# Fewer meetings between stages, more raw weight places and quarter columns in the embedding stages, and a norm without GpSimd in the output projections

## The diff under test

- `Phase`: the semaphores of a stage are no longer cleared at its end with a second meeting; the next stage clears them at the head of its block, and one clear and one meeting stand at the program's end.
- `mixer_out`: the norm of a tile is two `scalar_tensor_tensor` passes on VectorE, (y - mean) * gain and then * rstd + shift, which writes the result row; the split of the next stage's first weight row goes to VectorE too, and GpSimd has no work there. The warm-up at the end is 7 or 6 rounds for 20 or 12.
- `gated_embedding`: raw gate weights go through twelve places (the ring's four and eight new ones), so that the first eight half rows that the stage loads wait for no place, where before each waited for a place of four; the second tile of p is loaded and split later. The last tile is made of a half and two quarters of the columns, with the second quarter in the other gate bank; each of the three parts has its own tanh, sums and store. Tile 6's transposes for the next stage stand between the two quarters.

The core of the diff (the other stages only take the new `past` argument and `ph.block()`):

```diff
-    def clear(self):
-        self.nc.clear_and_free_semaphores(self.semaphores)
-        self.nc.all_engine_barrier()
+    def block(self):
+
+        if self.past:
+            self.nc.clear_and_free_semaphores(list(self.past))
+        self.past[:] = self.semaphores
+        return self.enter_context(self.nc.Block())
...
+MORE_RAW = 8
...
             pe.wait_ge(mixed_made, 5)
-            warm_up(pe, c, out[0], 20 if parts else 12)
+            warm_up(pe, c, out[0], 7 if parts else 6)
...
-                if i >= 2:
-
-                    dve.wait_ge(x_made, i - 1)
...
                 step(dve.bn_aggr(moments[:, b], stats[:, b]), var_made)
                 dve.wait_ge(rstd_made, i + 1)
-                step(dve.tensor_scalar(mixed[:, b], mixed[:, b], moments[:, b, 0:1], rstd[:, b:b + 1],
-                                       ALU.subtract, ALU.mult))
                 if i == 0:
                     dve.wait_ge(ln_loaded, 32)
-                step(dve.tensor_tensor(mixed[:, b], mixed[:, b], gain[:], ALU.mult), scaled)
-
-        @block.gpsimd
-        def _(pool):
-            step = Step(pool, pool_step)
-
-            def lead_row():
-                pool.wait_ge(lead_high, 1)
-                step(pool.tensor_tensor(lead_lo[:, 0], ring[:, 0], lead_hi[:, 0].bitcast(F32), ALU.subtract), lead_low)
-
-            if parts:
-                lead_row()
-            pool.wait_ge(ln_loaded, 32)
-            for i in range(NT - 1):
-                pool.wait_ge(scaled, i + 1)
-                step(pool.tensor_tensor(x1[:, turns[i]], mixed[:, i % 2], shift[:], ALU.add), x_made)
-                if i == 4 and not parts:
-                    lead_row()
-
-
-def gated_embedding(nc, c, ring, ahead, after, x1, p_turned, w_gate, w_proj, out_dram, xh, xl, stored, final, ln_g, ln_b, spare, weights, more, p_first, name):
+                step(dve.scalar_tensor_tensor(mixed[:, b], mixed[:, b], moments[:, b, 0:1], gain[:], ALU.subtract, ALU.mult))
+                step(dve.scalar_tensor_tensor(x1[:, t], mixed[:, b], rstd[:, b:b + 1], shift[:], ALU.mult, ALU.add))
+                if i == LEAD_AT:
+                    dve.wait_ge(lead_high, 1)
+                    step(dve.tensor_tensor(lead_lo[:, 0], ring[:, 0], lead_hi[:, 0].bitcast(F32), ALU.subtract), lead_low)
...
+HALVES = (slice(0, HALF), slice(HALF, D))
+LAST_PARTS = (slice(0, HALF), slice(HALF, HALF + HALF // 2), slice(HALF + HALF // 2, D))
+STORES = 16 * (NT - 1 + len(LAST_PARTS))
...
+        raw = [half_rows(ring)[:, n] for n in (2, 3, 0, 1)] + [more_raw[:, n] for n in range(MORE_RAW)]
+        RAW = len(raw)
...
-        FIRST, LOADED = 2, 2
...
-                k, cols = n // 2, slice(n % 2 * HALF, (n % 2 + 1) * HALF)
-                sp.wait_ge(w_low, n - FIRST - RAW + 1)
-                sp.dma_start(w_raw[:, n % RAW], w_gate[(k - KP) * P:(k - KP + 1) * P, cols]).then_inc(w_loaded[n % RAW], 16)
+                k, m, cols = n // 2, n - FIRST, slice(n % 2 * HALF, (n % 2 + 1) * HALF)
+                if m >= RAW:
+                    sp.wait_ge(w_low, m - RAW + 1)
+                sp.dma_start(raw[m % RAW], w_gate[(k - KP) * P:(k - KP + 1) * P, cols]).then_inc(w_loaded[m % RAW], 16)
...
-            load_p(1)
-            for n in range(RAW + LOADED, 2 * KW):
+            for n in range(FIRST + LOADED, 2 * KW):
                 load_w(n)
+                if n == FIRST + LOADED + 1:
+                    load_p(1)
...
-                sp.wait_ge(half_used, 2 * t + 2)
-                sp.dma_start(out_dram[t * P:(t + 1) * P, :], x1[:, t]).then_inc(stored, 16)
+                if t < NT - 1:
+                    sp.wait_ge(half_used, 2 * t + 2)
+                    sp.dma_start(out_dram[t * P:(t + 1) * P, :], x1[:, t]).then_inc(stored, 16)
+            for n, cols in enumerate(LAST_PARTS):
+                sp.wait_ge(half_used, 2 * NT - 1 + n)
+                sp.dma_start(out_dram[(NT - 1) * P:NT * P, cols], x1[:, NT - 1, cols]).then_inc(stored, 16)
...
-                    gates(t, k, (0,) if ends else (0, 1))
+                    if ends:
+                        gates(t, k, LAST_PARTS[0:1], half_made)
+                    else:
+                        gates(t, k)
...
                 if ends:
                     for k in range(KT):
-                        gates(t, k, (1,))
-                        if k == 4:
-                            flip_both("x2", NT - 2)
+                        gates(t, k, LAST_PARTS[1:2], quarter_made)
+                    flip_both("x2", NT - 2)
+                    for k in range(KT):
+                        if k == 0:
+                            pe.wait_ge(tanh_made, 2 * NT - 2)
+                        gates(t, k, LAST_PARTS[2:3], tile=NT % 2)
...
             def sigmoid(t, half):
-                if t == NT - 1 and half == 0:
+                act.wait_ge(gate_made, t + 1)
+                if 2 * t + half:
+
+                    act.wait_ge(half_used, 2 * t + half)
+                step(act.activation(tanh[:], gate[t % 2][:, HALVES[half]], ACT.Tanh, scale=0.5),
+                     tanh_made)
+
+            def last_sigmoid(n):
+
+                t, cols = NT - 1, LAST_PARTS[n]
+                if n == 0:
                     act.wait_ge(half_made, 1)
+                elif n == 1:
+                    act.wait_ge(quarter_made, 1)
                 else:
                     act.wait_ge(gate_made, t + 1)
-                if 2 * t + half:
-
-                    act.wait_ge(half_used, 2 * t + half)
-                step(act.activation(tanh[:], gate[t % 2][:, half * HALF:(half + 1) * HALF], ACT.Tanh, scale=0.5),
-                     tanh_made)
+                act.wait_ge(half_used, 2 * t if n == 0 else 2 * t + 1)
+                step(act.activation(tanh[:, own_part(cols)], gate[NT % 2 if n == 2 else t % 2][:, cols], ACT.Tanh, scale=0.5), tanh_made)
...
-                    if n >= RAW + LOADED:
-                        act.wait_ge(w_loaded[n % RAW], 16 * (n // RAW - (1 if n % RAW < LOADED else 0)))
-                    step(act.activation(part(k, slice(n % 2 * HALF, (n % 2 + 1) * HALF))[0], w_raw[:, n % RAW], ACT.Copy),
+                    m = n - FIRST
+                    if m >= LOADED:
+                        act.wait_ge(w_loaded[m % RAW], 16 * (m // RAW + (0 if m % RAW < LOADED else 1)))
+                    step(act.activation(part(k, slice(n % 2 * HALF, (n % 2 + 1) * HALF))[0], raw[m % RAW], ACT.Copy),
...
-            high_p(1)
             for k in range(KP + 1, KW):
                 high_weights(k)
+                if k == KP + 2:
+                    high_p(1)
...
-            sigmoid(NT - 1, 0)
+            last_sigmoid(0)
             if not last:
                 high_rows()
+            last_sigmoid(1)
             high_parts("x2", NT - 2)
-            sigmoid(NT - 1, 1)
+            last_sigmoid(2)
...
+            def last_add(n):
+                t, cols = NT - 1, LAST_PARTS[n]
+                share = tanh[:, own_part(cols)]
+                dve.wait_ge(proj_made, t + 1)
+                dve.wait_ge(tanh_made, 2 * t + n + 1)
+                step(dve.scalar_tensor_tensor(share, share, 1.0, proj[:, cols], ALU.add, ALU.mult))
+                step(dve.scalar_tensor_tensor(x1[:, t, cols], share, 0.5, x1[:, t, cols], ALU.mult, ALU.add), half_used)
...
 
 
```

More of the change, by code:

```diff
@@ L29, with __init__ @@
 class Phase(ExitStack):
-    def __init__(self, nc, name):
+    def __init__(self, nc, name, past):
         super().__init__()
-        self.nc, self.name, self.semaphores = nc, name, []
-        self.callback(self.clear)
+        self.nc, self.name, self.past, self.semaphores = nc, name, past, []
     def sb(self, name, shape, dtype=F32):
@@ L205 @@
 LEAD_ROWS = 2
+LEAD_AT = 4
+MORE_RAW = 8
 PARTS = 8
@@ L210, with delta_net @@
 OUT_ROWS = tuple(range(10, 26, 2))
-def delta_net(nc, c, ring, turned_input, after, xh, xl, gates, w_in, gate_bias, a_log_dram, conv_w, norm_g, g_rows_dram, weights, qkvz_space, o_t,
+def delta_net(nc, past, c, ring, turned_input, after, xh, xl, gates, w_in, gate_bias, a_log_dram, conv_w, norm_g, g_rows_dram, weights, qkvz_space, o_t,
               w_out, residual):
-    with Phase(nc, "gdn") as ph:
+    with Phase(nc, "gdn", past) as ph:
         sb, ps, sem = ph.sb, ph.ps, ph.sem
@@ L279, in delta_net @@
         part_made, part_taken = sem("part_made"), sem("part_taken")
-        block = ph.enter_context(nc.Block())
+        block = ph.block()
         def q_squares(h):
@@ L999, in _, with mixer_out @@
                         convolve(it, u, part)
-def mixer_out(nc, c, ring, ahead, after, o, parts, residual, w_out, ln_g, ln_b, w_hi, w_lo, x1, final, weights, lead, more, name):
-    with Phase(nc, name) as ph:
+def mixer_out(nc, past, c, ring, ahead, after, o, parts, residual, w_out, ln_g, ln_b, w_hi, w_lo, x1, final, weights, lead, more, name):
+    with Phase(nc, name, past) as ph:
         sb, ps, sem = ph.sb, ph.ps, ph.sem
@@ L1018, in mixer_out @@
         ln_loaded = sem("ln_loaded")
```

(79 more changed lines are left out.)

## The program it belongs to

```python
def reference(x, p, ln_g, ln_b, ...):
    for i in range(DEPTH):              # DEPTH = 2
        y = gdn_mixer(x, ...) if i == 0 else fox_mixer(x, ...)   # both end in  o @ w_out
        x = layer_norm(DN_ALPHA * x + y, ln_g[i], ln_b[i])
        gate = jax.nn.sigmoid((x @ ple_w_gate[i]).astype(F32))   # 1024 x 1024
        x = x + (gate * (p[i] @ ple_w_proj[i]).astype(F32)).astype(x.dtype)   # p: 1024 x 256
    return x
```

## Where the time went without the edit

| | |
|---|---|
| time, median of 3 | 1734.79 us (1733.97 to 1734.89) |
| the profiled execution's own time | 1734.34 us |
| its span | 1732.6 us |
| mean granted TensorE clock, share of full speed | 0.994 |
| busy: TensorE products | 1676.5 us (97%) |
| busy: VectorE | 945.4 us (55%) |
| busy: ScalarE | 808.0 us (47%) |
| busy: GpSimd | 317.4 us (18%) |

### Profiler output for the unedited kernel

How to read it: one execution, slowest core, us unless ns; L and a number is a source line. 1 busy time by engine, 2 the same in 40 slices (tenths; PEclk the granted TensorE clock), 3 DMA queues, 4 the chain that set the end, 5 groups by cost and what they waited for, 6 DMA issues and landing times. The chain is left out here.

```text
span 1732.6 us, 28935 instructions
## 1 busy us (share of the span) xinstructions
PE 1676.5 (97%) x11181; PEld 1278.6 (74%) x11181; DVE 945.4 (55%) x1721; ACT 808.0 (47%) x1304; POOL 317.4 (18%) x245
## 2 busy tenths in 40 slices
PE   9999999999999989899999999999999999899998
PEld 6777777777777767778888787666666665688786
DVE  5757666575766634854374361445444454577533
ACT  4746466474646642142233333556555665531411
POOL 5213212121321252300000002122221221013000
PEclk9999999999999999999999999999999999999999
DMA  6202020210101121141122024111111101051411
GB/s 161 63 26 50 13 50 17 58 38 26 50 13 38 62 98 62 40 147 44 51 69 67 13 61 87 30 45 32 45 48 31 44 21 42 9 174 52 131 46 52
DMA packets 118648, 95.48 MB, mean 55 GB/s; under 512 B 19760, under 2 KB 102896, under 8 KB 118512
## 3 DMA queue, kind: packets, MB, share of 16 engines
q1 hardware_dynamic: 118512, 93.64, 19.1%
HBM read 85.13 MB, written 8.49 MB: 54 GB/s over the span
## 5 line engine op out<-in xcount | busy, mean ns | idle before, releaser
L454 PE MATMUL gdn_unit<-part_hi,weights_hi 128*128 128x512 f32 x496 | 225.6, 455 | 0.0
L456 PE MATMUL gdn_unit<-part_hi,weights_lo 128*128 128x512 f32 x496 | 195.3, 394 | 0.0
L455 PE MATMUL gdn_unit<-part_lo,weights_hi 128*128 128x512 f32 x496 | 194.1, 391 | 0.0
L2518 DVE CUSTOM_DVE_ANT_0 fa_probs<-fa_scores,fa_decay 128x896 f32<-128x896 f32 (+7 forms) x128 | 97.0, 758 | 121.5 <-PE fa_scores L2332 73.7
L888 DVE SCALAR_TENSOR_TENSOR x<-gdn_raw,gdn_taps,x 128x512 f32<-128x512 f32 x144 | 129.6, 900 | 24.0 <-ACT x L686 19.1
L418 POOL TENSOR_TENSOR weights_lo<-ring,weights_hi 128x1024 fp32r<-128x1024 f32 x31 | 75.1, 2424 | 250.4 <-ACT weights_hi L666 250.4
L2465 ACT ACTIVATE fa_probs_t<-fa_turned 128x512 f32<-128x512 f32 (+1 forms) x96 | 52.3, 544 | 139.1 <-PE fa_turned L2349 138.6
L2459 ACT ACTIVATE fa_probs<-fa_probs,fa_top 128x896 f32<-128x896 f32 (+7 forms) x128 | 99.4, 777 | 22.1 <-DVE fa_top L2518 18.4
L1350 PE MATMUL e_gate<-e_w_hi,part_hi 128*128 128x512 f32 x256 | 102.7, 401 | 6.5 <-DVE e_w_lo L1542 3.6
L456 PEld LDWEIGHTS gdn_unit<-part_hi,weights_lo 128*128 128x128 f32 x496 | 93.1, 188 | 20.9
L454 PEld LDWEIGHTS gdn_unit<-part_hi,weights_hi 128*128 128x128 f32 x496 | 93.7, 189 | 16.1 <-issue 3.6
(11 more groups left out here) (374 smaller groups left out, 3739.4 us busy)
## 6 DMA issues: line engine op xcount, KB each, us to landing
ring<-in_gdn_w_in_dram SPq DMA_DIRECT2D x31, 512.0 KB, 4.2
ring<-in_fox_w_in_dram SPq DMA_DIRECT2D x20, 512.0 KB, 4.8
ring<-in_ple_w_gate_dram SPq DMA_DIRECT2D x32, 256.0 KB, 3.1
fa_decay<-c_rows_scratch SPq DMA_DIRECT2D x64, 128.0 KB, 3.1
gdn_g_bc<-g_rows_scratch SPq DMA_DIRECT2D x8, 512.0 KB, 8.6
ring<-in_fox_w_in_dram SPq DMA_DIRECT2D x16, 256.0 KB, 2.9
x_scratch<-x SPq DMA_DIRECT2D x8, 512.0 KB, 2.9
m_old<-x_scratch SPq DMA_DIRECT2D x8, 512.0 KB, 3.5
```

What stands on the lines that cost most here:

```text
L454: pe.matmul(out, w_hi[:, j % 2, k, :], xh[:, k, ts], start=(k == 0), stop=False)
L455: pe.matmul(out, w_hi[:, j % 2, k, :], xl[:, k, ts], start=False, stop=False)
L456: mm = pe.matmul(out, w_lo[:, j % 2, k, :], xh[:, k, ts], start=False, stop=(k == KT - 1))
L2518: step(dve.tensor_tensor_reduce(probs[:, n % 3, blocks(e)], scores[head][:, blocks(e)], decay[:, head, blocks(e)], 1.0, 3e38, ALU.add, ALU ...
```

## Expected

TensorE, busy 97% of the span, was taken to set the time, so only its gaps could be won: seams 7 + fills 3 + end 0 + output projections 1 = 11 us, giving 1724 us, range 1715 to 1730.

## Measured

Change in run time: -0.67%.

The changed kernel takes 1723.36 us (median; 1722.08 to 1723.94) where the kernel before takes 1734.84 us in the same comparison: a ratio of 0.9933 with a 95% interval of 0.9916 to 0.9950, 11.5 us less. The profiled execution, the shortest of its four, took 1722.08 us with a span of 1720.1 us, 12.5 us less than the span before.

A forecast was written before the change was run, and what follows sets the result against it.

The forecast's parts named there:

- Seams: At six seams: dropping one of two meetings saves 1.2 us each, 7 us; the shorter warm-up fits into what is left.
- Fills: In both embedding fills: twelve raw places take loads out of VectorE's chain, 3 us, half of TensorE's 6.4 us waits.
- End: After the last product: 256 columns save about 1 us, but products taking over half of 0.24 us eat it: net 0.
- Output projections: In the output projections: TensorE waits for neither split nor norm midway, only the tail before a seam gains: 1 us.
- The feared slower end: In both embeddings: 256-column products as long as 512-column ones, 11.5 us more, seams keep 2.4 us: 1743 us; slower chance 0.04.

## Looking back

### Why the prediction was right, and where its steps were not

The forecast was 1724 us, the measured time is 1723.4, and the direction and the sum of 11 us hold (11.5 by the times, 12.5 between the profiled spans). The main cause is the six seams, 7.6 of these 12.5 us, in two nearly equal halves: fewer warm-up rounds and the dropped meetings. That the sum came out is in part luck: the meetings gave half of what was forecast, and the warm-up rounds, which the forecast put at nothing, gave the other half.

- **Seams, forecast 7 us: right in size, half wrong in cause.** The step was that VectorE's end sets the last seam, so that the 2.4 us from there to the next stage are two meetings, that dropping one saves 1.2 us at each of six seams, and that the shorter warm-up only fits into what is left. But TensorE idled for only 0.84 us there: its own warm-up rounds ended last. The six seams gave 7.6 us in the traces, and about half of that is the warm-up. Before, TensorE ran 20 rounds (4.62 us, to 743.47) behind the first output projection while VectorE sat idle for 4.54 us; the meeting waits for TensorE's rounds too. With only the rounds cut in the kernel before, the time fell from 1735.14 to 1731.19 us; with only the old rounds put back in the changed kernel it rose to 1727.67, and the two seams behind the output projections grew by 4.0 us.
- **The meeting itself costs 0.5 to 1.0 us, not 1.2, and at one seam nothing.** With only the second meetings, and the clearing before them, put back in the changed kernel, it took 1728.03 us, and its six seams were 1.04, 0.55, 0.63, 0.08, 0.63 and 0.76 us longer, 3.7 us together. With the 4.0 us of the rounds that makes up the 7.6 us. The 0.08 is the seam from values to attention. There GpSimd's first instruction follows ScalarE's by 0.59 us in the changed kernel (1049.64 and 1049.05), while before both started together (1057.12), and TensorE's first product comes 0.15 us behind GpSimd in both. That the cleared semaphores, now at the head of the stage, hold GpSimd up is argued from this order; no run took the clearing away by itself.
- **Fills, forecast 3 us: 3.4 in one pair of traces, 1.4 in another, and not by the step that was forecast.** The step was that twelve places take the loads out of the chain of splits. With the four places back the time stayed at 1723.58 us and the fills grew by 0.6 us: ScalarE waits for loads again, and TensorE, whose 96 products of 0.227 us make 22 of these 25 us, hardly does. The second tile of p at its old place, in the middle of the weights, costs 0.5 us in the fill that ran at full clock and at most 1.1 us in both. The rest is partly chance: the fills of 27.43 and 26.42 us in the profiled execution before were 25.85 and 26.00 us in the kernel before with only its warm-ups cut, where the embedding's code is the same. In the first fill the raw loads held ScalarE for 8.0 us in the former execution and for 5.8 in the latter. What the two changes give together is open.
- **End, forecast 0: 0.7 us won.** Products on 256 columns step by 0.12 us, somewhat more than half of 0.227, as feared, and cost 0.33 and 0.40 us in the two embeddings. But from the last product to the end it takes 4.74 us for 6.21: 0.8 us less in tanh and the two VectorE passes, nearly the 1 us of the forecast, and 0.6 us less behind VectorE's last sum, where the store now moves a quarter row (128 KB for 512). The forecast left the store out. No run changed this part by itself.
- **Output projections, forecast 1 us: 0.65 us in the traces, and at another place.** The step was that TensorE waits for neither the split nor the norm in the middle, so that only the tail can gain. With the old norm put back alone the kernel took 1724.64 us, the products of the first output projection took 57.89 us for 57.24, and the seam behind it did not change. TensorE did wait in the middle: 5.4 us for VectorE's low halves with GpSimd's sums beside them, 4.7 without. VectorE's splits no longer last up to 2.77 us beside GpSimd, but 0.69; nearly all of the rest was hidden behind TensorE.

The Trainium skill says on its page "SBUF — State Buffer", section "Who interferes with whom", that a VectorE instruction with two inputs in SBUF contends with a GpSimd instruction that reads SBUF, and that "Issue order, not op shape, decides who blocks." The trace agrees: a split of two SBUF tensors that takes 0.69 us alone took 2.77 us when it started 0.6 us into a GpSimd sum of 2.8 us, and ended 0.55 us behind that sum; a split that started 0.1 us ahead of the sum took its 0.69 us.

The feared slower end, that a 256-column product costs as much as one of 512 columns, did not come: the traces show steps of 120 and 227 ns, so that cutting a product's columns in two costs 13 ns. The Trainium skill's page "TensorE: Matmul & The Clock Gate", section "Back-to-back issue gap", gives N / 2.4 + 2.5 ns at full clock, by which the two steps would be 109 and 216 ns; the traces show 11 ns more for each, and the measurement decides.

### What to carry to other kernels

Work that is only there to keep an engine busy before a meeting is on the path once it outlasts the real work: read its end against the last real instruction of every other engine. The time from one engine's end to the next stage is not the price of the meeting unless that engine ended last. Price a meeting of all engines at a seam where nothing else differs. And where an engine has work of its own for nearly the whole stretch (22 of 25 us here), taking waits out of the chain that feeds it moves little.

### What the runs showed of the hardware

- One meeting leaves TensorE idle for 0.30 us when its own rounds end last, two meetings for 0.84 us; where VectorE ends together with them it is 0.51 us with one and 1.06 us with two; a stage whose VectorE ends last starts 0.55 to 0.58 us later with one meeting.
- The granted clock of the first 8 us of the second output projection differed between executions: 1.00 in the profiled ones before and after, 0.90 with the second meetings put back, 0.87 with the old rounds and 0.71 with the early tile of p, with 0.7 to 2.0 us more for the products of that stage. That is as much as several parts of this change are worth, and a time alone would have put it down to the edit.
- Before, the clock fell there too, to 0.51 (the lower of its two levels, 1.2 of 2.4 GHz, for nearly the whole stretch) while TensorE ran the warm-up rounds ahead of these products, and was back at 1.00 when they began. The first product came 3.79 us after the first of these rounds, and 3.73 us in the changed kernel at 1.00, so there the lower clock cost almost nothing. What made it fall in some executions and not in others is open.
